# One VectorE operation for masking and maximum in the attention, and another form of choice, expert order and first gather in routing and experts

## The diff under test

In the attention, the operation that scales and masks the scores also returns their maximum, for the selected blocks and for the window, and the two separate reductions are gone. In routing, `choose` finds the four largest logits with VectorE's eight-largest operation and two scans over 32 columns in place of comparisons of 32 by 32 columns. The order of the experts is worked out on 32 partitions, with two small matmuls that bring it to one, in place of comparisons on one partition. The constant table for those comparisons is no longer loaded. At the start of the pass over the experts, GpSimd clears its output tile after the first gathers in place of before them, SyncE waits for the second of these gathers before it loads the down-projection weights, and TensorE branches by the width of the first expert before it turns its rows in place of after.

```diff
--- before.py
+++ after.py
@@ -70,19 +70,22 @@
         zero = sb("zero", [P, D // 4])
         st = sb("st", [P, 3, NT])
         L = sb("L", [P, N_EXP])
-        cmp1 = sb("cmp1", [P, N_EXP, N_EXP])
-        cmp2 = sb("cmp2", [P, N_EXP, N_EXP])
-        lower = sb("lower", [P, N_EXP, N_EXP])
+        above = sb("above", [P, N_EXP])
+        level = sb("level", [P, N_EXP])
+        upto = sb("upto", [P, N_EXP])
         rank = sb("rank", [P, N_EXP])
+        largest = sb("largest", [P, 8])
         sel = sb("sel", [P, N_EXP])
 
         before = sb("before", [P, NT + 1, N_EXP])
         G = sb("G", [P, N_EXP])
         mx = sb("mx", [P, 1])
         den = sb("den", [P, 1])
-        total = sb("total", [1, N_EXP])
-        key = sb("key", [1, N_EXP])
-        turn_of = sb("turn_of", [1, N_EXP])
+        keys = sb("keys", [N_EXP, N_EXP])
+        smaller = sb("smaller", [N_EXP, N_EXP])
+        same = sb("same", [N_EXP, N_EXP])
+        own = sb("own", [N_EXP, 4])
+        numbers = sb("numbers", [P, 1])
         width_of = sb("width_of", [1, N_EXP])
         upper = sb("upper", [P, P])
         ones = sb("ones", [P, P])
@@ -106,7 +109,7 @@
         PC = pb("PC", [P, BANK])
         q = sems(nc, ctx, "r_ld_x r_ld_c r_po r_x2 r_ss r_ms r_sq r_h r_st_x r_st_ha r_st_hb r_st_x0 r_st_h0 r_tp r_hT r_lg "
                           "r_logit r_pool r_padst r_sel r_pos r_exp r_ent r_scat r_back r_dve r_mxn r_cnt r_pos_out r_ld_up "
-                          "r_total " + " ".join(f"r_ld_w{k}" for k in range(DC)))
+                          "r_total r_own r_ordered " + " ".join(f"r_ld_w{k}" for k in range(DC)))
         block = ctx.enter_context(nc.Block())
         h_stored = (q["r_st_ha"], q["r_st_hb"])
         x_rows = T["x"].rearrange("o (t p) d -> (o t) p d", p=P)
@@ -117,8 +120,6 @@
                 sp.dma_start(wout[:, k, :], T["w_out"][0, k * P:(k + 1) * P, :]).then_inc(q[f"r_ld_w{k}"], 16)
             sp.dma_start(wr[:, :, :], T["moe_wr"][0].rearrange("(k p) e -> p k e", p=P)).then_inc(q["r_ld_c"], 16)
             sp.dma_start(upper[:, :], T["c_upper"]).then_inc(q["r_ld_c"], 16)
-            sp.dma_start(lower[:, :, :].rearrange("p a b -> p (a b)"),
-                         T["c_lower"].broadcast_to([P, N_EXP * N_EXP])).then_inc(q["r_ld_c"], 16)
 
             sp.wait_ge(q["r_ld_x"], 16 * NT)
             for s in range(4):
@@ -192,7 +193,7 @@
                     last.then_inc(q["r_tp"], 1)
                 pe.wait_ge(q["r_hT"], 2 * i + 2)
                 if i == 0:
-                    pe.wait_ge(q["r_ld_c"], 16 * 5)
+                    pe.wait_ge(q["r_ld_c"], 16 * 4)
                 else:
                     pe.wait_ge(q["r_logit"], i)
                 for k in range(DC):
@@ -220,15 +221,20 @@
             positions(NT - 1)
             pe.wait_ge(q["r_logit"], NT)
             nc.tensor.matmul(PL[:, 0:N_EXP], ones[:, :], before[:, NT, :], start=True, stop=True).then_inc(q["r_total"], 1)
+            pe.wait_ge(q["r_own"], 1)
+            pe.wait_ge(q["r_pos_out"], NT)
+            nc.tensor.matmul(PC[0:1, P:P + N_EXP], own[:, 0:1], same[:, :], start=True, stop=True)
+            nc.tensor.matmul(PC[0:1, P + N_EXP:P + 2 * N_EXP], numbers[0:N_EXP, :], same[:, :], start=True, stop=True
+                             ).then_inc(q["r_ordered"], 1)
 
         @block.vector
         def _(dve):
             link = chained(dve, q["r_dve"])
-            dve.wait_ge(q["r_ld_c"], 16 * 5)
-            dve.wait_ge(q["r_pool"], 4)
+            dve.wait_ge(q["r_ld_c"], 16 * 4)
+            dve.wait_ge(q["r_pool"], 5)
             nc.vector.memset(before[:, 0, :], 0.0)
             for j in range(TOP_K):
-                nc.vector.memset(places[:, j, :], float(j))
+                nc.vector.memset(places[:, j, :], float(j + 1))
                 last = nc.vector.tensor_copy(entry[:, :, j, 0], tok[:, :])
             link(last)
 
@@ -237,18 +243,19 @@
                 dve.wait_ge(q["r_lg"], i + 1)
                 nc.vector.tensor_tensor(L[:, :], PL[:, 0:N_EXP], br[:, :], ALU.add).then_inc(q["r_logit"], 1)
                 dve.wait_ge(q["r_logit"], i + 1)
-                link(nc.vector.tensor_reduce(mx[:, :], L[:, :], AX.X, ALU.max))
-                nc.vector.tensor_scalar(G[:, :], L[:, :], mx[:, 0:1], None, ALU.subtract).then_inc(q["r_mxn"], 1)
-
-                other = L[:, None, :].broadcast_to([P, N_EXP, N_EXP])
-                own = L[:, :, None].broadcast_to([P, N_EXP, N_EXP])
-                nc.vector.tensor_tensor(cmp1[:, :, :], other, own, ALU.is_gt)
-                link(nc.vector.tensor_tensor(cmp2[:, :, :], other, own, ALU.is_equal))
-                link(nc.vector.tensor_tensor(cmp2[:, :, :], cmp2[:, :, :], lower[:, :, :], ALU.mult))
-                link(nc.vector.tensor_tensor(cmp1[:, :, :], cmp1[:, :, :], cmp2[:, :, :], ALU.add))
-                link(nc.vector.tensor_reduce(rank[:, :], cmp1[:, :, :], AX.X, ALU.add))
-                link(nc.vector.tensor_scalar(sel[:, :], rank[:, :], TOP_K - 0.5, None, ALU.is_lt))
+                link(nc.vector.max(out=largest[:, :], in_=L[:, :]))
+                nc.vector.tensor_scalar(G[:, :], L[:, :], largest[:, 0:1], None, ALU.subtract).then_inc(q["r_mxn"], 1)
+
+                nc.vector.tensor_scalar(level[:, :], L[:, :], largest[:, TOP_K - 1:TOP_K], None, ALU.is_equal)
+                link(nc.vector.tensor_scalar(above[:, :], L[:, :], largest[:, TOP_K - 1:TOP_K], None, ALU.is_gt))
+                link(nc.vector.tensor_reduce(mx[:, :], above[:, :], AX.X, ALU.add))
+                link(nc.vector.tensor_tensor_scan(upto[:, :], ones[:, 0:N_EXP], level[:, :], mx[:, 0:1], ALU.mult, ALU.add))
+                link(nc.vector.scalar_tensor_tensor(out=level[:, :], in0=upto[:, :], scalar=TOP_K + 0.5, in1=level[:, :],
+                                                    op0=ALU.is_lt, op1=ALU.mult))
+                link(nc.vector.tensor_tensor(sel[:, :], above[:, :], level[:, :], ALU.add))
                 nc.vector.tensor_tensor(before[:, i + 1, :], before[:, i, :], sel[:, :], ALU.add).then_inc(q["r_sel"], 1)
+                link(nc.vector.tensor_tensor_scan(upto[:, :], ones[:, 0:N_EXP], sel[:, :], 0.0, ALU.mult, ALU.add))
+                link(nc.vector.tensor_tensor(rank[:, :], upto[:, :], sel[:, :], ALU.mult))
                 link(nc.vector.tensor_tensor(pick[:, :, :], rank[:, None, :].broadcast_to([P, TOP_K, N_EXP]), places[:, :, :],
                                              ALU.is_equal))
                 dve.wait_ge(q["r_exp"], i + 1)
@@ -304,33 +311,30 @@
             nc.vector.tensor_copy(T["counts"][:, N_EXP:N_EXP + 1], den[0:1, :]).then_inc(q["r_cnt"], 1)
             dve.wait_ge(q["r_cnt"], 2)
 
-            nc.vector.tensor_copy(total[:, :], PL[0:1, 0:N_EXP])
-            link(nc.vector.tensor_copy(key[:, :], PL[0:1, 0:N_EXP]))
-            link(nc.vector.memset(key[:, 0:1], -1.0))
-            square = [1, N_EXP, N_EXP]
-            other = key[:, None, :].broadcast_to(square)
-            own = key[:, :, None].broadcast_to(square)
-            nc.vector.tensor_tensor(cmp1[0:1, :, :], other, own, ALU.is_lt)
-            link(nc.vector.tensor_tensor(cmp2[0:1, :, :], other, own, ALU.is_equal))
-            link(nc.vector.tensor_tensor(cmp2[0:1, :, :], cmp2[0:1, :, :], lower[0:1, :, :], ALU.mult))
-            link(nc.vector.tensor_tensor(cmp1[0:1, :, :], cmp1[0:1, :, :], cmp2[0:1, :, :], ALU.add))
-            link(nc.vector.tensor_reduce(turn_of[:, :], cmp1[0:1, :, :], AX.X, ALU.add))
-            link(nc.vector.tensor_scalar(turn_of[:, :], turn_of[:, :], float(LIST_K), None, ALU.mult))
-
-            link(nc.vector.tensor_tensor(cmp1[0:1, :, :], ecol[0:1, :, None].broadcast_to(square),
-                                         turn_of[:, None, :].broadcast_to(square), ALU.is_equal))
-            nc.vector.tensor_scalar(key[:, :], ecol[0:1, :], 1.0 / LIST_K, None, ALU.mult)
-            link(nc.vector.tensor_tensor(cmp2[0:1, :, :], cmp1[0:1, :, :], total[:, None, :].broadcast_to(square), ALU.mult))
-            link(nc.vector.tensor_tensor(cmp1[0:1, :, :], cmp1[0:1, :, :], key[:, None, :].broadcast_to(square), ALU.mult))
-            link(nc.vector.tensor_reduce(total[:, :], cmp2[0:1, :, :], AX.X, ALU.add))
-            link(nc.vector.tensor_reduce(key[:, :], cmp1[0:1, :, :], AX.X, ALU.add))
-            link(nc.vector.tensor_scalar(width_of[:, :], total[:, :], float(WIDTHS[0]), None, ALU.is_gt))
+            count, key, turn_of = own[:, 0:1], own[:, 1:2], own[:, 2:3]
+            all_counts = PL[0:N_EXP, 0:N_EXP]
+            nc.vector.tensor_copy(keys[:, :], all_counts)
+            link(nc.vector.tensor_tensor(same[:, :], all_counts, T["ident"][0:N_EXP, 0:N_EXP], ALU.mult))
+            nc.vector.memset(keys[:, 0:1], -1.0)
+            link(nc.vector.tensor_reduce(count, same[:, :], AX.X, ALU.add))
+            link(nc.vector.tensor_copy(key, count))
+            link(nc.vector.memset(own[0:1, 1:2], -1.0))
```

(50 more changed lines are left out.)

## The program it belongs to

```python
# sparse attention, per block of 128 queries and per head: two masked softmaxes
s = jnp.einsum('bkgqd,bkqnld->bkgqnl', qc, kg) * scale     # selected blocks
p = masked_softmax(s.reshape(B, Hk, G, SEL_Q_BLOCK, -1), mask.reshape(B, Hk, 1, SEL_Q_BLOCK, -1))
...
s_win = jnp.einsum('bkgiqd,bkird->bkgiqr', qw, k_band) * scale     # window of 256
p_win = masked_softmax(s_win, win_mask)
...
# routing and experts
logits = (hf @ wr + br).astype(jnp.float32)
top_v, top_e = lax.top_k(logits, TOP_K)                    # 4 of 32
gate = jax.nn.softmax(top_v, axis=-1)
...
    u = h_pad[tok] @ w1[e] + b1[e]
    glu = jnp.minimum(u[:, :D_FF], SWIGLU_LIMIT)
    lin = jnp.clip(u[:, D_FF:], -SWIGLU_LIMIT, SWIGLU_LIMIT)
    act = glu * jax.nn.sigmoid(SWIGLU_ALPHA * glu) * (lin + 1.0)
    y = act @ w2[e] + b2[e]
    return y * g[:, None].astype(y.dtype)
...
out = jnp.zeros((T + 1, D), y_rows.dtype).at[row_tok].add(y_rows.reshape(n_rows, D))
```

## The kernel as it stood

| | us |
|---|---|
| time, median of 3 runs | 3280.49 (3274.74 to 3282.73) |
| the profiled execution's own time | 3284.34 |
| its span in the profile | 3282.5 |

### Profiler output for the unedited kernel

How to read it: one execution, slowest core, us unless ns; L and a number is a source line. 1 busy time by engine, 2 the same in 40 slices (tenths; PEclk the granted TensorE clock), 3 DMA queues, 4 the chain that set the end, 5 groups by cost and what they waited for, 6 DMA issues and landing times. The chain is left out here.

```text
span 3282.5 us, 60216 instructions
## 1 busy us (share of the span) xinstructions
PE 2925.6 (89%) x23549; PEld 2392.9 (73%) x23550; DVE 1611.6 (49%) x3980; ACT 677.0 (21%) x1457; POOL 291.7 (9%) x467
## 2 busy tenths in 40 slices
PE   6977999978888888795799999999999999999995
PEld 4555544435655656453799999999999999999984
DVE  3424787606566665367344544454444444434321
ACT  2213554412322222121111111111111101110000
POOL 0000000001111101112101110010110110101000
PEclk9986999989999999896899999999999999999998
DMA  4000000010000000441899999998999989877741
GB/s 173 0 2 12 1 1 1 0 51 1 21 2 21 2 21 2 149 159 37 272 305 310 308 303 294 304 314 261 301 296 298 300 262 290 284 240 255 231 127 31
DMA packets 389568, 512.33 MB, mean 156 GB/s; under 512 B 20616, under 2 KB 300840, under 8 KB 389416
## 3 DMA queue, kind: packets, MB, share of 16 engines
q1 hardware_dynamic: 369128, 440.91, 40.7%
q0 software_dynamic: 18848, 64.53, 7.5%
q10 hardware_dynamic: 1440, 4.74, 0.4%
HBM read 472.10 MB, written 38.04 MB: 155 GB/s over the span
## 5 line engine op out<-in xcount | busy, mean ns | idle before, releaser
L517 PE MATMUL x_PU<-x_hT,w 128*128 128x128 f32 (+5 forms) x8192 | 1020.2, 288 | 39.0 <-issue 39.0
L517 PEld LDWEIGHTS x_PU<-x_hT,w 128*128 128x128 f32 x8192 | 1006.6, 193 | 53.6 <-issue 46.5
L563 PE MATMUL x_PY<-x_act_T,x_w 128*128 128x128 f32 (+5 forms) x4096 | 517.4, 285 | 0.0
L563 PEld LDWEIGHTS x_PY<-x_act_T,x_w 128*128 128x128 f32 x4096 | 501.8, 191 | 3.1
L644 ACT ACTIVATE x_sig<-x_glu 128x256 f32<-128x256 f32 x256 | 106.7, 417 | 1350.8 <-DVE x_glu L672 1350.8
L672 DVE TENSOR_SCALAR x_glu<-x_PU,x_bias 128x256 f32<-128x256 f32 x256 | 123.8, 484 | 531.1 <-PE x_PU L517 531.1
L689 DVE TENSOR_SCALAR x_yT<-x_PY,x_bias 128x256 f32<-128x256 f32 x256 | 112.0, 479 | 370.8 <-PE x_PY L563 370.8
L745 POOL DMA_INDIRECT out_rows<-x_ysb,x_idx_out x54 | 87.1, 1613 | 1399.8 <-DVE x_ysb L701 1276.2
L1712 PE MATMUL f_PX<-xnT,f_W 128*128 128x512 f32 x384 | 169.7, 600 | 6.3 <-DMA f_W<-in_w_in 6.3
L1712 PEld LDWEIGHTS f_PX<-xnT,f_W 128*128 128x128 f32 x384 | 73.6, 193 | 99.2 <-issue 92.7
L939 PE MATMUL p_PP<-w_nsa,xnT 128*128 128x512 f32 (+1 forms) x384 | 141.7, 529 | 3.0 <-ACT gates L980 1.5
(11 more groups left out here) (820 smaller groups left out, 3740.8 us busy)
## 6 DMA issues: line engine op xcount, KB each, us to landing
w<-in_moe_w SPq DMA_DIRECT2D x256, 1024.0 KB, 7.6
x_w<-in_moe_w SPq DMA_DIRECT2D x64, 2048.0 KB, 7.7
f_W<-in_w_in SPq DMA_DIRECT2D x12, 512.0 KB
w_nsa<-in_w_in SPq DMA_DIRECT2D x8, 652.0 KB, 13.6
yT<-in_x SPq DMA_DIRECT2D x8, 512.0 KB, 7.6
yT<-in_nsa_cmp_w SPq DMA_DIRECT2D x2, 2048.0 KB, 11.8
wout<-in_w_out SPq DMA_DIRECT2D x8, 512.0 KB, 13.1
x<-in_x ACTq DMA_DIRECT2D x8, 512.0 KB
```

The lines of the kernel that those rows point to most:

```text
L517: last = nc.tensor.matmul(PU[:, c % 4, side, 0:N], w1[c // 2][:, k, side, (c % 2) * P:(c % 2 + 1) * P], hT[:, k, 0:N], start=(k == 0), sto ...
L563: last = nc.tensor.matmul(PY[:, pair % 2, c % 2, 0:N], w2[c // 4][:, k, (c % 4) * P:(c % 4 + 1) * P], act_T[:, k, 0:N], start=(k == 0), st ...
```

## Forecast, written ahead of the run

The prediction took three touched stretches as each bound otherwise, with TensorE busy for 336 of 363 us in the attention. Attention 15, routing 9 and border 14 us sum to 38 us, giving 3242 us, range 3224 to 3262.

## Timing with the edit

Faster: a run takes 1.2% less time than it did.

| | before | after |
|---|---|---|
| time, median, us | 3281.61 (3274.74 to 3284.13, 4 runs) | 3238.1 (3237.15 to 3244.61, 4 runs) |
| ratio to before | | 0.9876, 95% interval 0.9862 to 0.9889 |
| profiled execution's own time, us | 3284.34 | 3244.61 |
| its span, us | 3282.5 | 3242.8 |
| VectorE busy, us | 1611.6 | 1492.3 |

By the ratio the kernel is 1.24% faster: 40.7 us of 3281.61, with an interval of 36.4 to 45.3 us (the two medians differ by 43.5 us). The two spans differ by 39.7 us. Reading the same events in both traces splits that difference without a gap. The attention is taken to its last output, which came at 661.5 us before, and so some 20 us behind the 640 us named above as its end.

The account below looks back on a forecast made before the run.

Parts of the forecast that it names:

- Attention, predicted 15 us: Attention, 277 to 640 us: removing 79.6 us of VectorE reductions cuts TensorE's waits for the exponentials, worth 15 us.
- The fused operation as long as the masking alone: Attention: assumed that masking which also returns the maximum lasts about as long as masking alone.
- A fused operation at twice or three times that length: Attention: at twice the length it keeps its time, kernel 3257 us; at three times, about 50 us more, 3307 us.
- Choice of experts, predicted 9 us: Routing: a shorter choice is free up to 1480 us; the last two tiles save 4.5 us each, 9 us.
- Order of the experts, predicted 4 us: Border of routing and experts: shorter order leaves GpSimd's list read-back last, landing in an estimated 4 us; barrier 4 us earlier.
- First gather and first matmul, predicted 3 + 3 + 4 us: Start of experts' pass: gather issues about 3 us earlier, lands some 3 us sooner without weights; TensorE's 5.3 us issue shrinks by 4.
- Experts bound by TensorE and unchanged: Experts' stretch: bound by TensorE, so its time stays.

## Afterwards

### Why the prediction was right

The prediction was 3242 us, a gain of 38 us on the 3280.49 us known then; measured were 3238.1 us, a ratio of 0.9876, or 40.7 us (36.4 to 45.3). **The main cause is three chains that became shorter on the path of a TensorE-bound kernel, not the 119 us of VectorE work that went away (1611.6 to 1492.3 us busy). In the two profiled executions the attention took 18.0 us less, 11.9 of them idle time of TensorE, the choice of experts at the end of routing gave 9.6 us, and the border between routing and experts 11.7 us.** That makes 33.2 us shown as the change's. The other 6.1 us in the attention are TensorE's busy time at a higher granted clock. As the timed gain is at least 36.4 us by its interval, part of them is probably the change's as well, but no run shows it.

**Attention, predicted 15 us, measured 18.0, of which 11.9 are shown.** The reasoning was that TensorE is busy nearly all the time, so that of the 79.6 us of removed reductions only the part counts in which TensorE waits for exponentials, which follow the maximum. The mechanism held, and its size was 3 us too large: TensorE's waits for the exponentials fell from 22.5 to 10.7 us, and its whole idle time in the attention from 32.5 to 20.6 us. That the stretch as a whole shrank by more, from 384.1 to 366.1 us, was not foreseen. TensorE was busy for 345.5 us in place of 351.6 with the same matmuls, at a mean granted clock of 0.94 in place of 0.92 (between its levels of 1.2 and 2.4 GHz). In six more kernels with the same fused operation the attention took 362.4 to 370.2 us, with 18.1 to 22.9 us idle. TensorE was busy for 341.7 to 345.7 us in five of them, but for 352.1 us in one, at 0.92, as before. So two executions of the same attention can differ by more than those 6.1 us, and with one trace of the kernel before their cause stays open. With only the attention changed, the kernel ran at 0.9949 of the time before, about 17 us (10.8 to 22.3), which fits 12 us and 18 us alike. With the same reductions put back on VectorE behind the maximum that ScalarE needs, VectorE was busy for 275 us again, and the attention took 366.5 us with 22.9 us of TensorE idle: what counted was mainly the delay between scores and exponentials.

**The fused operation as long as the masking alone: it held.** A window of 384 columns took 552 ns against 546, and 83 ns for reading out the maximum. A fused operation at twice or three times that length, the way in which the kernel could have become slower, did not come.

**Choice of experts, predicted 9 us, measured 9.6.** The reasoning was that a shorter choice is free as long as TensorE has the next tile to project, and counts in the last two tiles. It held. Up to 1480 us TensorE was not quite without a gap (77.05 us busy of 80), but none of its waits there was for the choice. In the last tile it took 2.3 us in place of 7.2 from the logits to TensorE's first matmul with the choice. With the old choice and its constant table put back, routing up to the read-back of the list took 190.5 us again against 180.6, TensorE's two waits for the choice 18.9 us against 8.9, and the kernel 10 us more by the ratios.

**Order of the experts, predicted 4 us, measured 1.6: the term that was wrong.** The prediction saw that GpSimd would take over as the last to arrive at the barrier, and gave it an estimated 4 us from the issue of the list's read-back to its landing, with no row for it. The landing was not the mistake: it took 3.0 us (2.9 before). What was left out is what GpSimd does behind it, a DRAIN instruction of 3.49 us at the end of the phase, the same length in all eight traces. After, VectorE finished the order at 1521.1 us, the read-back was issued at 1523.4 and landed at 1526.3, the DRAIN ended at 1530.0, and GpSimd went on at 1530.9, 7.6 us behind the issue. Before, this took 9.2 us with VectorE arriving last. So GpSimd's own way to the barrier had been hidden by only 1.6 us. With the old order put back it was 9.2 us again. An order that is 10.5 us shorter bought 1.6 us. What the DRAIN waits for, no run shows.

**First gather and first matmul, predicted 3 + 3 + 4 us, measured 3.2 + 2.7 + 4.2.** The gather was issued 1.3 us behind GpSimd's first instruction in place of 4.6. It then took 4.4 us to the first turned row in place of 7.1; with the weights not held back it took 7.7 us. Holding them back cost nothing that shows: ahead of the down-projection matmuls TensorE was idle for 0.0 us in the whole pass. From there to the first matmul it took 6.2 us in place of 10.4, as the branch is now taken while the gather runs; with the rows turned ahead of the branch, TensorE waited 6.67 us for issue again, and the stretch was 11.7 us. The Trainium skill, Runtime: NRT & Kernel Launch, section "Instruction fetch mechanics", says that a taken branch whose target is not in the fetched window must fetch it by DMA before execution goes on. The trace agrees: before, the branch itself took 6.46 us, and one packet of 0.02 MB on an instruction queue of the DMA falls into it. After, it took 4.14 us and ended before the gather had landed.

**Experts bound by TensorE and unchanged: it held within scatter.** From the first matmul on it took 1700.0 us against 1702.7, and 1701.2 to 1704.8 us in six kernels that share this part. Untouched RWKV took 700.4 us in the profiled execution after against 696.9 before, and 696.0 to 696.7 us in the six experiments, so its 3.5 us belong to that execution and not to the change. The two happen to nearly cancel in the difference of the spans.

The sum came out well partly by luck: the idle time in the attention was put 3 us too high and the order 2.4 us too high, and 6.1 us of TensorE's busy time, which the prediction had not counted, made up for most of both.

### What to carry to other kernels

Where one engine bounds a stretch, price a saving on another engine by the bounding engine's waits for it, not by its busy time: here 79.6 us of VectorE work in the attention was worth 11.9 us of TensorE's idle time, and 9.6 of them stayed with the work back behind the delay. Compare TensorE's busy time for the same matmuls in several executions before a difference in it is put down to a change. At a barrier write down when each engine arrives, with what it does behind its last transfer: a chain that arrives last by 1.6 us is worth 1.6 us, however much of it is removed. Work that does not need the first transfer (a branch, a clear, a register load) belongs in its shadow, and large transfers belong behind a small one that everybody waits for.

### What was not expected of the hardware

- GpSimd reached the barrier only some 6.7 us behind the issue of the list's read-back, a plain load of 256 KB that landed after 3.0 us. A DRAIN instruction of 3.49 us stood between.
- Two scans over 128x32 took 218 ns (starting from a constant) and 284 ns (starting from a value per partition), where a plain operation of that size took 192 ns, and the eight-largest operation 195 ns. The Trainium skill, DVE: opcode table, instruction layouts, handler registers and perf-mode slots, section "6. Datapath and trigger behaviour", says that the built-in scan runs at half throughput; the trace agrees in sign, with 26 ns more on 32 columns. That is little of the whole, as most of the 192 ns does not grow with the columns: 1024 columns took 1.22 us, so by estimate from these two lengths about 160 ns.
- With the rows turned ahead of the branch, the wait for issue was 6.67 us, longer than the 5.32 us before, and TensorE's load of the width took 1325 ns in place of 485. The branch took 6.2 to 6.9 us in the three traces in which the DMA engines were full during it, and 3.9 to 4.3 us in the other five, where their share was 0.66 to 0.80. Whether the full DMA engines lengthened it was not tested by itself.
